# Four weight sums of each seven-product group: vector adds replaced by accumulating transfers issued from GpSimd, with other signs and another order of the products

## The chip, the cores and the metric

The kernel runs on one core of a Trainium2 chip. The metric is device time in microseconds, from launch to end. All arithmetic is fp32 in meaning: each matrix product runs on TensorE as three float32r products of a high and a low part (high times high, high times low, low times high).

## The reference, cut to what matters

One inference step of a two-layer encoder over 512 prompt tokens and 8 x 16 sample tokens, 640 tokens in all. Layer 0 mixes with selected sparse attention, layer 1 with an SSD (Mamba-2) recurrence, and each layer ends in a squared-ReLU MLP:

```python
def sqrelu_mlp(h, w_up, w_down):
    a = jax.nn.relu(h @ w_up)
    return (a * a) @ w_down
# in trunk, for each of the 2 layers:
    x = x + out.astype(x.dtype)
    x = x + sqrelu_mlp(rmsnorm(x, norm_ffn[i]), mlp_w_up[i], mlp_w_down[i]).astype(x.dtype)
```

`w_up` is 1024 x 4096 and `w_down` 4096 x 1024. The change touches only the product with `w_down`, in both layers.

## The kernel before, in words

The tokens stand along the free dimension in two halves of TH = 320 columns, the features along the 128 partitions. TensorE is fed by two stages: ScalarE copies a 128x512 weight tile to its high part in float32r (`weight_hi`, line 1395, tiles HT/HTx), and VectorE subtracts it from the source for the low part (`weight_lo`, line 1406, tiles LT/LTx). HT has a ring of 5 tiles and LT a ring of 6, so a high part may be written once the product five before it is done, a low part once the product six before it is done. Both engines work through the products in the order in which TensorE takes them.

The MLP of a layer runs in 4 quarters of the 4096 hidden features. A quarter has 8 pairs, numbered g: four "up" pairs and then four "down" pairs. A pair is one 128-wide column block at distance 512 with its partner, and its weights are four quarters A11, A12, A21, A22 of 128x4x128 fp32 (256 KB each) that SyncE loads (`load_quarter`, line 1350) into one of two sets of raw tiles: RW for even g, RWx for odd g. An up pair, and a down pair of the last quarter, does four products of 24 matmuls. A down pair of the first three quarters is done by Winograd's form of Strassen's scheme on a 2x2 split (rows of weights by halves of tokens): seven products of 12 matmuls (`down_pe`, line 1490) in place of eight. These are the seven-product groups: 3 quarters x 4 pairs x 2 layers = 24.

Seven products need four sums of weight quarters, S1 = A21 + A22, S2 = S1 - A11, S3 = A11 - A21, S4 = A12 - S2, and four sums of hidden blocks, T1 to T4. Before, VectorE forms the weight sums in `weight_sum` (lines 1371, 1374, 1377, 1379) in the low-part tile of the product that will use them (LF and LFx are fp32 views of LT and LTx); `weight_hi` and `weight_lo` then read them there. The products stand in the order A11, S1, S2, S4, S3, A12, A22 (`DNW`), each with its hidden block (`DNB`). Each result lies in one of four PSUM banks, and VectorE adds it into its accumulator (`take`, lines 1700 and 1702) before the bank's next use four products later. `down_dve` gives VectorE's fixed order: take product 0, low part of product 3, take product 1, low part of product 4, and so on, with the sums for the next pair between them. The products' low parts are thus made one to two products ahead.

The last up pair of a quarter is followed at once by the first down pair, whose hidden blocks are still being made: relu (line 1518, VectorE), square (line 1523, ScalarE), the sums T1 to T4 (lines 1535 to 1546, VectorE), high parts HH (line 1571, ScalarE) and low parts HL (line 1579, VectorE). TensorE waits for the block of this last pair only before the last three of the 12 matmuls of each product (`k == 3`).

GpSimd adds squares for the norms (`chunk_pool`, lines 254 and 257) ahead of an MLP and at its end, and has nothing to do in between. SyncE issues its transfers strictly in order. A raw quarter is loaded again once its last reader of two pairs before is done.

Of the kernel before, what the change touches and what calls it, by code (L numbers as in the profile page):

```python
# [85 lines left out]
def build(nc, A, O, S):  # L86
# [311 lines left out]
    wi_out = sem("wi_stored"); wi_col = sem("wi_columns_landed")  # L398
# [9 lines left out]
    vs_out = sem("new_values_stored")  # L408
# [847 lines left out]
    SUMS = ("S1", "S2", "S4", "S3")  # L1256
    SUM_OF = {"S1": ("A21", "A22"), "S2": ("A11",), "S4": ("A12",), "S3": ("A11", "A21")}
# [93 lines left out]

    def load_pair(sp, g):
# [3 lines left out]
        else:  # L1356
            w, r, c = A["mlp_w_down"][layer], 1024 * q, P * j
        src = {"A11": w[r:r + 512, c:c + P], "A12": w[r + 512:r + 1024, c:c + P],
               "A21": w[r:r + 512, c + 512:c + 512 + P], "A22": w[r + 512:r + 1024, c + 512:c + 512 + P]}
        for name in ("A11", "A12", "A21", "A22") if in_rows(g) else ("A21", "A22", "A11", "A12"):  # L1360
            load_quarter(sp, g, name, src[name])

    def weight_sum(dve, g, s):
        n, m = op_of(g, s), 4 * downs(g)
        for name in SUM_OF[s]:
            t, count = raw_tile(g, name)
            dve.wait_ge(sw_in[t], count)
        wait_l(dve, n)
        out = LF[l_tile(n)]
        if s == "S1":  # L1370
            dve.tensor_tensor(out, raw_quarter(g, "A21"), raw_quarter(g, "A22"), ALU.add).then_inc(sw_sum, 1)
        elif s == "S2":
            dve.wait_ge(sw_sum, m + 1)
            dve.tensor_tensor(out, LF[l_tile(op_of(g, "S1"))], raw_quarter(g, "A11"), ALU.subtract).then_inc(sw_sum, 1)
        elif s == "S4":
            dve.wait_ge(sw_sum, m + 2)
            dve.tensor_tensor(out, raw_quarter(g, "A12"), LF[l_tile(op_of(g, "S2"))], ALU.subtract).then_inc(sw_sum, 1)
        else:
            dve.tensor_tensor(out, raw_quarter(g, "A11"), raw_quarter(g, "A21"), ALU.subtract).then_inc(sw_sum, 1)

    def weight_source(n):
        w = weight(n)
        return raw_quarter(pair_of(n), w) if w[0] == "A" else LF[l_tile(n)]

    def weight_hi(act, n, end):
# [6 lines left out]
        else:  # L1392
            act.wait_ge(sw_sum, 4 * downs(g) + SUMS.index(w) + 1)
# [3 lines left out]
    def weight_lo(dve, n, end):  # L1397
        if n >= end:
            return
        g, w = pair_of(n), weight(n)  # L1400
        dve.wait_ge(sw_hi, n + 1)
        if w[0] == "A":
            wait_l(dve, n)
        elif w in ("S1", "S2"):
            dve.wait_ge(sw_sum, 4 * downs(g) + SUMS.index(w) + 2)
# [69 lines left out]
    def down_pe(pe, g):  # L1475
        n0, first = op0(g), g % 8 == 4
        for i in range(7):
# [8 lines left out]
            for k in range(4):  # L1486
                if first and k == 3:
                    pe.wait_ge(h_lo, split_count(g - 1, HSEQ[1][i]))
# [1767 lines left out]
```

## Time and profile before

| what | value |
|---|---|
| median of 3 runs | 1828.74 us (1828.14 to 1831.5) |
| the profiled execution's own time | 1829.13 us |
| its span | 1827.2 us |
| TensorE busy | 1795.8 us, 98% |
| VectorE busy | 1261.6 us, 69% |
| ScalarE busy | 797.6 us, 44% |
| GpSimd busy | 311.0 us, 17% |
| transfers | 178.39 MB, mean 98 GB/s |
| granted TensorE clock | full throughout |

The busy share of TensorE is made of pipelined matmuls: one lasts about 309 ns, but in the MLP a new one starts about every 147 ns. The cadence of the starts, not the length of one, gives the length of a product. Times within a stage are microseconds from the start of the span.

### The profile page before, as it was taken

What the parts mean: (1) busy time and instruction counts of PE and PEld (TensorE: products, weight loads), DVE (VectorE), ACT (ScalarE), POOL (GpSimd) and SP (SyncE); (2) the same over time, 40 slices, a digit from 0 to 9 for tenths busy, and PEclk for the clock granted to TensorE, in tenths of its full rate; (3) what the DMA queues carried; (4) which work ended last, traced back from release to release, by engine and by line L of the source; (5) the groups of instructions that cost most, each with busy time, mean ns of one, the idle gap of its engine ahead of it and who ended that gap; (6) DMA issues with size and microseconds to landing.
All of it is one profiled execution on the core that took longest, in us unless ns stands there. A gap on an engine that the chain in (4) does not pass through costs nothing.

```text
span 1827.2 us, 34864 instructions
## 1 busy us (share of the span) xinstructions
PE 1795.8 (98%) x13097; PEld 1698.6 (93%) x13097; DVE 1261.6 (69%) x2352; ACT 797.6 (44%) x1412; POOL 311.0 (17%) x351
## 2 busy tenths in 40 slices
PE   8999989999999999999999999999999999999998
PEld 7887657999999999999999999998999999999998
DVE  4498966458586685458788888888535867758554
ACT  4223765334343433436544655456333434334332
POOL 0003653200000000113343343422020000000001
PEclk9999999999999999999999999999999999999999
DMA  6382145322323132213444334444333231322321
GB/s 160 74 131 72 43 119 145 93 81 70 92 63 101 53 110 75 78 48 111 139 136 138 106 120 123 145 140 158 109 93 91 69 94 53 116 64 71 98 65 58
DMA packets 310866, 178.39 MB, mean 98 GB/s; under 512 B 39056, under 2 KB 303344, under 8 KB 309712
## 3 DMA queue, kind: packets, MB, share of 16 engines
q1 hardware_dynamic: 307904, 173.49, 33.6%
q10 hardware_dynamic: 2832, 3.15, 0.5%
q8 instruction: 85, 1.39, 0.3%
q14 instruction: 45, 0.37, 0.1%
HBM read 156.43 MB, written 19.99 MB: 97 GB/s over the span
## 4 chain that ended last, share of the span: by engine, by line
PE 77%; DVE 4%; issue 2%; ACT 2%; DMA 1%; SPq 0%; DVEq 0%; ACTq 0%
PE psum L1444 28%; PE psum L203 26%; PE psum L1490 15%; PE psum L618 1%; PE psum L622 1%; PE psum L582 1%; PE psum L569 1%; DMA KP<-cache_k 1%; PE psum L594 1%; ACT HH L1571 1%; PE psum L563 0%; PE psum L605 0%; PE psum L551 0%; PE psum L1466 0%; PE psum L2659 0%
## 5 line engine op out<-in xcount | busy, mean ns | idle before, releaser
L203 PE MATMUL psum<-b2H,WH 128*128 128x320 f32 x896 | 213.8, 320 | 1.2 <-DVE b2L L1250 0.7
L203 PE MATMUL psum<-b2H,WL 128*128 128x320 f32 x896 | 204.0, 309 | 0.0
L203 PE MATMUL psum<-b2L,WH 128*128 128x320 f32 x896 | 203.8, 309 | 0.0
L1444 PE MATMUL psum<-b2H,HT 128*128 128x320 f32 x816 | 186.2, 309 | 0.0
L1444 PE MATMUL psum<-b2L,HT 128*128 128x320 f32 x816 | 186.0, 309 | 0.0
L191 ACT ACTIVATE WH<-W 128x1024 fp32r<-128x1024 f32 x89 | 94.0, 1056 | 193.1 <-PE psum L203 182.8
L1490 PE MATMUL psum<-HH,HT 128*128 128x320 f32 x544 | 168.6, 310 | 1.3 <-DVE HL L1579 1.3
L1490 PE MATMUL psum<-HL,HT 128*128 128x320 f32 x544 | 168.6, 310 | 0.0
L203 PEld LDWEIGHTS psum<-b2H,WH 128*128 128x128 f32 x896 | 146.3, 188 | 11.2 <-issue 8.4
L1444 PE MATMUL psum<-b2H,LT 128*128 128x320 f32 x672 | 153.1, 309 | 0.0
L203 PEld LDWEIGHTS psum<-b2L,WH 128*128 128x128 f32 x896 | 149.8, 188 | 0.0
L203 PEld LDWEIGHTS psum<-b2H,WL 128*128 128x128 f32 x896 | 149.5, 188 | 0.0
L1518 DVE SCALAR_TENSOR_TENSOR HF<-psum,RS 128x640 f32<-128x640 f32 (+1 forms) x70 | 53.1, 766 | 135.2 <-PE psum L1444 129.1
L195 DVE TENSOR_TENSOR WL<-W,WH 128x1024 fp32r<-128x1024 f32 x89 | 131.0, 1472 | 21.7 <-ACT WH L191 21.4
L254 POOL COPY ACC<-SQ 128x640 f32<-128x640 f32 x4 | 4.3, 1069 | 819.4 <-ACT SQ L241 764.0
L1490 PE MATMUL psum<-HH,LT 128*128 128x320 f32 x448 | 138.8, 310 | 0.0
L1444 PEld LDWEIGHTS psum<-b2L,HT 128*128 128x128 f32 x816 | 136.4, 188 | 0.0
L1444 PEld LDWEIGHTS psum<-b2H,HT 128*128 128x128 f32 x816 | 136.3, 188 | 0.0
L1523 ACT ACTIVATE HF<-HF 128x640 f32<-128x640 f32 (+1 forms) x70 | 48.5, 693 | 189.9 <-DVE HF L1518 189.9
L203 PE MATMUL psum<-b1H,WH 128*128 128x320 f32 (+1 forms) x512 | 120.4, 316 | 0.8 <-DVE b1L L245 0.8
L203 PE MATMUL psum<-b1H,WL 128*128 128x320 f32 (+1 forms) x512 | 116.7, 309 | 0.3 <-DVE WL L195 0.3
L203 PE MATMUL psum<-b1L,WH 128*128 128x320 f32 (+1 forms) x512 | 116.4, 309 | 0.0
(422 smaller groups left out, 4300.5 us busy)
## 6 DMA issues: line engine op xcount, KB each, us to landing
W<-ssm_w_in SPq DMA_DIRECT2D x96, 256.0 KB, 3.1
RW<-mlp_w_up SPq DMA_DIRECT2D x64, 256.0 KB, 3.0
RWx<-mlp_w_up SPq DMA_DIRECT2D x64, 256.0 KB, 3.2
RW<-mlp_w_down SPq DMA_DIRECT2D x64, 256.0 KB, 3.0
RWx<-mlp_w_down SPq DMA_DIRECT2D x64, 256.0 KB, 3.1
bc<-scratch_acs SPq DMA_DIRECT2D x8, 1280.0 KB, 7.7
W<-attn_w_in SPq DMA_DIRECT2D x32, 256.0 KB, 3.8
prev<-state_ssm SPq DMA_DIRECT2D x16, 512.0 KB, 5.6
```

Of the source, the lines that this page charges most:

```text
L191: act.activation(WH[:, b.slot], W[:, b.slot], ACT.Copy).then_inc(w_hi, 1)
L195: dve.tensor_tensor(WL[:, b.slot], W[:, b.slot], WH[:, b.slot].bitcast(F32), ALU.subtract).then_inc(w_lo, 1)
L203: last = pe.matmul(psum[0:m, b.out + h, 0:TH], w[:, b.slot, k, 0:m], r[:, k, h * TH:(h + 1) * TH], start=(n == 0 and i == 0), stop=(n == K ...
L569: last = pe.matmul(bank(4, 1024, 2)[:, 256 * t:256 * t + 256], Btok[:, t * P:(t + 1) * P], xddt[:, :, t * P:(t + 1) * P], start=True, stop ...
L582: last = pe.transpose(bank(6, 1024, 2)[:, b * P:(b + 1) * P], prev[:, p, b], ident)
L594: last = pe.matmul(psum[:, 4 + i, 0:256], xddt[r, p, SEQ:T], Bx[r, 2 * i:2 * i + 2].rearrange("p b n -> p (b n)"), start=True, stop=True)
L618: pe.matmul(bank(6, T, 2)[64 * h:64 * h + 64, t * P:(t + 1) * P], xdt[:, p, t * P + 64 * h:t * P + 64 * h + 64], Wm[:, 2 * p + h, t * P:(t ...
L622: pe.matmul(psum[:, 4, (t - 1) * P:t * P], ST[:, t - 1, p * P:(p + 1) * P], C2[:, t * P:(t + 1) * P], start=True, stop=True)
L1444: last = pe.matmul(psum[:, row_bank(g, i // 2) + h, 0:TH], w[:, k], x, start=(kx == 0 and c == 0), stop=(kx == 7 and c == 2))
L1490: last = pe.matmul(down_bank(g, i), w[:, k], x[:, DNB[i], k], start=(k == 0 and c == 0), stop=(k == 3 and c == 2))
L1518: dve.scalar_tensor_tensor(t, src, 0.0, rs, ALU.max, ALU.mult).then_inc(h_rl, 1)
L1523: act.activation(t, t, ACT.Square).then_inc(h_sq, 1)
```

## The change

The four sums are now made in the raw tiles by accumulating transfers: the DMA reads a weight quarter from HBM again and adds it to what lies in the raw tile. Such a transfer can only add, so A11 and A12 enter with the opposite sign (the rows of the output that this negates are accumulated negated, and `take`, `unmix` and `combine` are adapted), and the sums become S1 = A21 + A22, S2 = S1 + A11, S4 = S2 + A12, all in A21's tile, and S3 = A11 + A21 in A11's tile. A sum overwrites its source, so an accumulation waits until the low part of the tile's last user is done. The order of the products is S1, A11, A12, S2, A22, S3, S4. Two counters, one for S1 and S3, one for S2 and S4, tell when they have landed.

```diff
-    DNW = ("A11", "S1", "S2", "S4", "S3", "A12", "A22")
-    DNB = (0, 1, 2, 5, 3, 4, 6)
+    DNW = ("S1", "A11", "A12", "S2", "A22", "S3", "S4")
+    DNB = ("T1", "B11", "B21", "T2", "T4", "T3", "B22")
...
+    SUM_IN = {"S1": "A21", "S2": "A21", "S4": "A21", "S3": "A11"}
+    ADDED = {"S1": "A22", "S2": "A11", "S4": "A12", "S3": "A21"}
...
-            if in_rows(before) or name != "A21":
-                sp.wait_ge(sw_lo, op_of(before, name) + 1)
-            if not in_rows(before):
-                sp.wait_ge(sw_sum, 4 * downs(before) + {"A22": 1, "A12": 3, "A11": 4, "A21": 4}[name])
+            last = name if in_rows(before) else {"A21": "S4", "A11": "S3"}.get(name, name)
+            sp.wait_ge(sw_lo, op_of(before, last) + 1)
...
+    def weight_sum(pool, g, s):
         if s == "S1":
-            dve.tensor_tensor(out, raw_quarter(g, "A21"), raw_quarter(g, "A22"), ALU.add).then_inc(sw_sum, 1)
...
+            t, count = raw_tile(g, "A21")
+            pool.wait_ge(sw_in[t], count)
         else:
-            dve.tensor_tensor(out, raw_quarter(g, "A11"), raw_quarter(g, "A21"), ALU.subtract).then_inc(sw_sum, 1)
+            pool.wait_ge(sw_lo, op_of(g, {"S2": "S1", "S3": "A11", "S4": "S2"}[s]) + 1)
+        if sum_count(g, s) > 16:
+            pool.wait_ge(sum_sem(s), sum_count(g, s) - 16)
+        pool.dma_start(raw_quarter(g, SUM_IN[s]), quarter(g, ADDED[s]).rearrange("(k p) c -> p k c", p=P),
+                       accum_op=ALU.add).then_inc(sum_sem(s), 16)
...
-    HSEQ = (("B11", "T1", "T2_T3", "B21_B22_T4"), ("B11", "T1", "T2", "B22", "T3", "B21", "T4"))
+    HSEQ = (("B11", "T1", "T2_T3", "B21_B22_T4"), ("B11", "T1", "B21", "T2", "T4", "T3", "B22"))
...
     def mlp_pool(pool, layer):
         for i in range(KC):
             chunk_pool(pool, 2 * layer + 1, i)
+        for g in range(32 * layer, 32 * layer + 32):
+            if not in_rows(g):
+                for s in ("S1", "S2", "S3", "S4"):
+                    weight_sum(pool, g, s)
         for i in range(KC - layer):
             chunk_pool(pool, 2 * layer + 2, i)
```

The diff also renames a counter of the attention stage (`wi_out` merged into `vs_out`), which moves no instruction.

VectorE at the start of a quarter's first down pair, before (T1F is T1, HF and HL the hidden blocks and their low parts, LF and LFx the sums, Y and xT the accumulators):

```order
L1535 TENSOR_TENSOR T1F<-HF 128x320
L1579 TENSOR_TENSOR HL<-HF,HH 128x320
L1579 TENSOR_TENSOR HL<-T1F,HH 128x320
L1377 TENSOR_TENSOR LFx_184<-RW_175,LFx_183 128x512
L1518 SCALAR_TENSOR_TENSOR HF<-psum,RS 128x320 x2
L1406 TENSOR_TENSOR LTx_181<-LFx_183,HT_177 128x512
L1539 TENSOR_TENSOR HF<-HF,T1F 128x320
L1379 TENSOR_TENSOR LF_180<-RW_175 128x512
L1544 TENSOR_TENSOR HF<-HF 128x320
L1546 TENSOR_TENSOR HF<-HF 128x320
L1700 COPY Y_172<-psum 128x320
L1579 TENSOR_TENSOR HL<-HF,HH 128x320
```

and the same place now:

```order
L1528 TENSOR_TENSOR T1F<-HF 128x320
L1572 TENSOR_TENSOR HL<-HF,HH 128x320
L1572 TENSOR_TENSOR HL<-T1F,HH 128x320
L1511 SCALAR_TENSOR_TENSOR HF<-psum,RS 128x320 x2
L1399 TENSOR_TENSOR LTx_180<-RW_175,HT_177 128x512
L1532 TENSOR_TENSOR HF<-HF,T1F 128x320
L1537 TENSOR_TENSOR HF<-HF 128x320
L1539 TENSOR_TENSOR HF<-HF 128x320
L1691 TENSOR_TENSOR xT<-psum,xT 128x320
L1572 TENSOR_TENSOR HL<-HF,HH 128x320
L1399 TENSOR_TENSOR LTx_181<-RW_175,HTx 128x512
```

The sums of lines 1377 and 1379 are gone from between the hidden blocks' steps; the first single block whose low part follows is now B21, which needs no sum, where it was T2.

GpSimd in the MLP, now (two down pairs of one quarter; nothing stood there before; RW_175 and RWx are the two sets of raw tiles):

```order
L1375 DMA RW_175<-mlp_w_down 128x4x128 [waits weight_sums_1_3,quarter_landed0]
L1375 DMA RW_175<-mlp_w_down 128x4x128 [waits weight_sums_2_4,quarter_lo]
L1375 DMA RW_175<-mlp_w_down 128x4x128 [waits weight_sums_1_3,quarter_lo]
L1375 DMA RW_175<-mlp_w_down 128x4x128 [waits weight_sums_2_4,quarter_lo]
L1375 DMA RWx<-mlp_w_down 128x4x128 [waits weight_sums_1_3,quarter_landed4]
L1375 DMA RWx<-mlp_w_down 128x4x128 [waits weight_sums_2_4,quarter_lo]
L1375 DMA RWx<-mlp_w_down 128x4x128 [waits weight_sums_1_3,quarter_lo]
L1375 DMA RWx<-mlp_w_down 128x4x128 [waits weight_sums_2_4,quarter_lo]
```

They stand in one queue, S1, S2, S3, S4 of a pair and then S1 of the next, so the next pair's S1 is behind this pair's S4, which waits for the low part of S2.

## Rows read from the trace of the kernel before

**Rows 1.** The page: TensorE in its list of busy times.
```profile
PE 1795.8 (98%) x13097; PEld 1698.6 (93%) x13097; DVE 1261.6 (69%) x2352; ACT 797.6 (44%) x1412; POOL 311.0 (17%) x351
```

**Rows 2.** Busy time by stretch: the four down pairs of three quarters.
```profile
core 0: us, PE busy (x) PEld busy (x) DVE busy (x) ACT busy (x) POOL busy (x), PEclk, DMA share, GB/s
417.90:468.00 50.10, 49.90 (x339) 49.47 (x339) 42.23 (x81) 20.23 (x37) 0.00 (x0) 1.00 0.31 90
524.00:574.00 50.00, 49.76 (x339) 49.34 (x337) 42.38 (x81) 20.42 (x37) 0.00 (x0) 1.00 0.31 89
1549.00:1599.00 50.00, 50.00 (x342) 50.00 (x342) 38.41 (x72) 17.16 (x29) 0.00 (x0) 1.00 0.36 106
```

**Rows 3.** Who kept TensorE idle before line 1490: us, times.
```profile
  DVE HL L1579: 4.2, 12
```

**Rows 4.** Timeline of TensorE: the stall in the third product of a quarter.
```profile
start us, us, engine line op out<-in xcount [idle before <-releaser]
422.58 0.31 PE L1490 MATMUL psum<-HH,LTx 128*128 128x320 f32 x1
423.09 0.41 PE L1490 MATMUL psum<-HH,HT 128*128 128x320 f32 x1 [0.20 <-DVE HL L1579]
423.34 0.31 PE L1490 MATMUL psum<-HL,HT 128*128 128x320 f32 x1
```

**Rows 5.** Timeline of VectorE, same place: start, duration, instruction.
```profile
418.35 0.68 DVE L1377 TENSOR_TENSOR LFx<-RW,LFx 128x512 f32<-128x512 f32 x1
418.95 0.88 DVE L1518 SCALAR_TENSOR_TENSOR HF<-psum,RS 128x320 f32<-128x320 f32 x2
420.75 0.69 DVE L1379 TENSOR_TENSOR LF<-RW 128x512 f32<-128x512 f32 x1
422.55 0.48 DVE L1579 TENSOR_TENSOR HL<-HF,HH 128x320 fp32r<-128x320 f32 x1
422.95 0.69 DVE L1406 TENSOR_TENSOR LTx<-LFx,HTx 128x512 fp32r<-128x512 f32 x1
```

**Rows 6.** Timeline of VectorE in the second pair: takes four products apart.
```profile
436.35 0.49 DVE L1700 COPY Y<-psum 128x320 f32<-128x320 f32 x1 [0.66 <-PE psum L1490]
443.41 0.49 DVE L1702 TENSOR_TENSOR xT<-psum,xT 128x320 f32<-128x320 f32 x1
```

**Rows 7.** One VectorE sum; one high part; one low part (ns min/median/max in the last two).
```profile
L1379 DVE TENSOR_TENSOR LF<-RWx 128x512 f32<-128x512 f32 x8 | 5.5, 689 | 0.0
...
L1395 ACT ACTIVATE HT<-RW x90: 612/632/639, 353.1 to 1777.0; 128x512 fp32r<-128x512 f32 x90
...
L1406 DVE TENSOR_TENSOR LT<-RW,HT x56: 678/682/2069, 362.6 to 1784.7; 128x512 fp32r<-128x512 f32 x56
```

**Rows 8.** The page: transfers by line, KB each, us from issue to landing.
```profile
RW<-mlp_w_down SPq DMA_DIRECT2D x64, 256.0 KB, 3.0
...
bc<-scratch_acs SPq DMA_DIRECT2D x8, 1280.0 KB, 7.7
...
prev<-state_ssm SPq DMA_DIRECT2D x16, 512.0 KB, 5.6
...
KP<-cache_k SPq DMA_DIRECT2D x8, 512.0 KB, 5.1
VP<-cache_v SPq DMA_DIRECT2D x8, 512.0 KB, 3.9
```

**Rows 9.** The page: SyncE's transfers, packets, MB, share of 16 engines.
```profile
q1 hardware_dynamic: 307904, 173.49, 33.6%
```

**Rows 10.** Timeline of SyncE's queue: loads of four quarters, start and duration.
```profile
391.37 2.26 SPq L1350 DMA_DIRECT2D RW<-mlp_w_down  x4
405.45 2.07 SPq L1350 DMA_DIRECT2D RWx<-mlp_w_down  x4
```

**Rows 11.** GpSimd's copy of 128x640 in the norms: ns min/median/max.
```profile
L254 POOL COPY ACC<-SQ x4: 937/1088/1162, 312.8 to 1764.5; 128x640 f32<-128x640 f32 x4
```

More of the change, by code:

```diff
@@ new lines, in quarter, with load_pair, sum_sem, sum_count @@
+        r, c = r + 512 * (name[2] == "2"), c + 512 * (name[1] == "2")
+        return w[r:r + 512, c:c + P]
+    def load_pair(sp, g):
+        for name in ("A11", "A12", "A21", "A22") if in_rows(g) else ("A21", "A11", "A12", "A22"):
+            load_quarter(sp, g, name, quarter(g, name))
+    def sum_sem(s):
+        return sw_13 if s in ("S1", "S3") else sw_24
+    def sum_count(g, s):
+        return 16 * (2 * downs(g) + (1 if s in ("S1", "S2") else 2))
+    def weight_sum(pool, g, s):
+        if s == "S1":
+            t, count = raw_tile(g, "A21")
+            pool.wait_ge(sw_in[t], count)
+        else:
+            pool.wait_ge(sw_lo, op_of(g, {"S2": "S1", "S3": "A11", "S4": "S2"}[s]) + 1)
[3 more added lines that the diff above has]
+                       accum_op=ALU.add).then_inc(sum_sem(s), 16)
@@ L1381, in weight_source @@
     def weight_source(n):
         w = weight(n)
-        return raw_quarter(pair_of(n), w) if w[0] == "A" else LF[l_tile(n)]
+        return raw_quarter(pair_of(n), SUM_IN.get(w, w))
     def weight_hi(act, n, end):
@@ L1487, in down_pe @@
                 if first and k == 3:
-                    pe.wait_ge(h_lo, split_count(g - 1, HSEQ[1][i]))
+                    pe.wait_ge(h_lo, split_count(g - 1, DNB[i]))
                 for c, (w, x) in enumerate(((HT[h_tile(n)], HH), (HT[h_tile(n)], HL), (LT[l_tile(n)], HH))):
-                    last = pe.matmul(down_bank(g, i), w[:, k], x[:, DNB[i], k], start=(k == 0 and c == 0),
+                    last = pe.matmul(down_bank(g, i), w[:, k], x[:, HB[DNB[i]], k], start=(k == 0 and c == 0),
                                      stop=(k == 3 and c == 2))
@@ L1510, in squares @@
     def squares(g, what):
-        return relus(g) + 1 + (("11_12", "22", "21") if g % 4 == 3 and g % 32 < 24 else ("11_12", "21_22")).index(what)
+        return relus(g) + 1 + (("11_12", "21", "22") if g % 4 == 3 and g % 32 < 24 else ("11_12", "21_22")).index(what)
     def relu(dve, g, what):
@@ L1649, in up_dve @@
         relu(dve, g, "11_12")
-        if j == 3 and not rows:
-            weight_sum(dve, g + 1, "S1")
-            weight_sum(dve, g + 1, "S2")
         if not first:
@@ L1668, in up_dve @@
             hidden_lo(dve, g, "T1")
-            weight_sum(dve, g + 1, "S4")
     def x_half(d, h):
@@ L1729, in down_act @@
         if j == 0:
-            square(act, h, "22")
+            square(act, h, "21")
         weight_hi(act, n + 3, end)
         if j == 0:
-            square(act, h, "21")
-            hidden_hi(act, h, "T2")
+            square(act, h, "22")
+            hidden_hi(act, h, "B21")
         weight_hi(act, n + 4, end)
         if j == 0:
-            hidden_hi(act, h, "B22")
+            hidden_hi(act, h, "T2")
         weight_hi(act, n + 5, end)
         if j == 0:
-            hidden_hi(act, h, "T3")
+            hidden_hi(act, h, "T4")
         weight_hi(act, n + 6, end)
         if j == 0:
-            hidden_hi(act, h, "B21")
-            hidden_hi(act, h, "T4")
+            hidden_hi(act, h, "T3")
+            hidden_hi(act, h, "B22")
         weight_hi(act, n + 7, end)
@@ L1775, in down_dve @@
         j, n, h = g % 4, op0(g), g - 1
-        ahead = j < 3
         if j == 0:
+            relu(dve, h, "21")
             relu(dve, h, "22")
-            relu(dve, h, "21")
         else:
@@ L1792, in down_dve @@
         if j == 0:
-            hidden_lo(dve, h, "T2")
+            hidden_lo(dve, h, "B21")
         weight_lo(dve, n + 3, end)
@@ L1797, in down_dve @@
         if j == 0:
-            hidden_lo(dve, h, "B22")
+            hidden_lo(dve, h, "T2")
         weight_lo(dve, n + 4, end)
```

71 lines of the change are left out of this document (19 added, 52 removed).

## The prediction

> **What bounds the kernel now.** I read the busy times first: TensorE is busy 1795.8 of 1827.2 us, VectorE 69% [rows 1]. Then the table by stretch over the down pairs, the only place that the change touches: TensorE 49.8 to 50.0 of 50 us, VectorE 38 to 42, GpSimd idle [rows 2]. So a faster VectorE gives back only what TensorE waits for. The view of line 1490 says how much: it stood 4.2 us behind the low parts of hidden blocks, in 12 pieces, two in each of the six quarters that have seven-product groups [rows 3]. In the timeline the matmuls start 0.147 us apart, but one starts at 423.09 after 422.58 and the next 0.25 later: about 0.46 us lost, in the third product of the quarter, whose block T2 got its low part at 422.55 to 423.03 [rows 4, 5]. The rest of the 31 us of idle time lies outside the edit.
>
> The unit of everything below is a product. Two takes four products apart start at 436.35 and 443.41 [rows 6]: 7.06/4 = 1.765 us a product, 12.35 us a pair, 49.4 us for four pairs.
>
> **What it removes.** 4 sums x 24 pairs = 96 VectorE adds of 0.69 us [rows 7], 66 us of VectorE's time. It pays only in the stall. At the quarter's start the add of line 1377 (begins 418.35, the next row 0.60 later) delays the relus, and that of line 1379 (420.75) the blocks behind it [rows 5]. Without the first, and without S1 and S2 ahead of it, the relus begin at about 418.1, when the last up product is out, rather than 418.95. The third product now uses B21, which needs no sum and no second square: relu 21 and relu 22, a low part of a weight, the sums T2, T4, T3 and the take come first, then its low part. From rows 5, less 0.85 for the start and 0.60 for line 1379, plus 0.5 because T2's sum now waits for the second square on ScalarE, it ends at about 422.1. TensorE asks for it at its tenth matmul, 417.9 + 2 x 1.765 + 9 x 0.147 = 422.75. T2 is asked for one product later, at 424.5, and T4, T3 and B22 later still, each one product behind the take ahead of it. So I take the whole 4.2 us as gone; that is the ceiling of the gain.
>
> The permutation itself costs nothing: the count of matmuls is the same, and the changed signs are the same instructions with another operation. The raw tile A21 is now released by S4's low part, about five products later than by the sum. SyncE's loads, strictly behind each other, then go out some 15 us before the pair needs them in place of 25 to 40 (today's: 391.37 for the pair that starts at 417.9 [rows 10]); a load takes 3.0 us [rows 8], so this is hidden.
>
> **What it adds.** 96 accumulating transfers of 256 KB from GpSimd. Call L the time from the moment its wait is met to the moment ScalarE sees the sum landed, and G the time that GpSimd is occupied by issuing one. A sum then passes through a high part (0.63) and a low part (0.68) [rows 7], with hops 1.35 us, before TensorE may use it. These are in series, since each sum overwrites the last: S2 is issued after S1's low part, S4 after S2's, and the next pair's S1 stands behind S4 in GpSimd's queue. In a steady pair that loop is S2 landed (L), high and low (1.35), S4 issued (G), the next S1 landed (L), high and low (1.35): 2L + G + 2.7 us. TensorE needs 12.35. Behind a waiting high part stand, on ScalarE, all later high parts, A22's and S3's too; behind a waiting low part, on VectorE, the takes, and TensorE needs the bank four products on. So nothing else can be done meanwhile.
>
> Over one quarter: the first pair's S1 is early (its quarters are loaded 26 us ahead [rows 10]) and so is S2. The chain begins when S2's low part of the first pair ends, about 422.7 - 0.1 = 422.6 (the row at 422.95 moved by the same shifts, to 422.0, and 0.69 long). It ends when product 7 of the fourth pair may start: S4, then S1, S2 of pair two, three and four, then S4 of pair four. With the first S4 only issued (G), that is seven landings, three issues in between and seven steps of 1.35: 7L + 3G + 9.45. On TensorE's own schedule that product starts at 417.9 + 27 x 1.765 = 465.55, 42.95 us after 422.6. The loss of a quarter is **7L + 3G - 33.5** us where positive, and there are six quarters.
>
> L is shown by no row. From below: a plain load of the same quarter lands 3.0 us after its issue. From above: 1280 KB take 7.7. An accumulation reads 256 KB from HBM and 256 KB of its destination, so its nearest rows are the reads of 512 KB: 5.1 and 5.6, with one of 3.9 [rows 8]. I take 5.3. G: SyncE spends 2.07/4 = 0.52 us on an issue [rows 10]; GpSimd writes the 512 row descriptors in software, and a pass of it over 128x640 takes 1.09 us [rows 11]. Bounds 0.5 and 3, I take 1.1. Loss: 7 x 5.3 + 3 x 1.1 - 33.5 = 6.9 us a quarter, 41.4 in six. **Sum: 41.4 - 4.2 = +37.2 us.** Against the profiled execution's 1829.13 us (span 1827.2) that is 1866.3; its time is 0.4 above the median shown, so against the median 1865.9. I say **1866 us**.
>
> The Trainium skill (DMA: Bandwidth & Descriptors, Anatomy of one DMA) puts a GpSimd-issued transfer at about 2.0 us plus its bytes over 436 GB/s: an estimate of 2.6 us for 256 KB. The plain load here takes 3.0 us from SyncE, more than the page's sum; by the page's price L would be under 4 even with a second read, and the sum would be the first rival's. The same page (SWDGE vs HWDGE vs iDMA) has the descriptors built by a program on GpSimd; no run shows yet what that costs for 512 pieces of 512 B.
>
> **Rivals.**
> *The landings fit.* If 7L + 3G is at most 33.5, so L up to 4.3 at G = 1.1, nothing is late and only the stall's end is left: 1828.7 - 4.2 = 1824.5 at best. For it: 3.0 us for the plain load, 3.9 for one kind of 512 KB. Against: the margin over a plain load is 1.3 us for another read of the destination, the software issue and the traffic. This is the case on the other side; it decides at L = 4.3.
> *The loads get in the way.* SyncE issues four quarters in 2.07 us [rows 10]. A packet costs 0.336 x 16 x 1827/307904 = 0.032 us of one engine [rows 9], a quarter of 512 packets over 16 engines 1.02 us, so a burst holds the engines 4 us. It is now released by S4's low part, exactly when the next S1 and S2 are in flight. If six of the seven landings become 1 us longer: 6 us a quarter, +36: 1902. For it: both share the 16 engines. Against: they are only 31% busy [rows 2].
> The Trainium skill (DMA: Bandwidth & Descriptors, Queues, rings and completion order) has each engine switch between queues packet by packet, which is how such a burst would stretch a landing.
> *GpSimd's issue is the bound.* With G = 3 and L = 7.7, the loss is 53.9 + 9 - 33.5 = 29.4 a quarter, 176 in all, less 4.2: 2001. From G = 3.1 on, four issues alone outlast a pair. For it: software writes 512 pieces; against: nothing in the trace.
> *The sums hide but the stall stays*, because B21 is no earlier than T2 was: 1829. It would need 0.65 us more on the path to 422.1.
>
> **How the numbers follow.** About 3.7 us (0.2%) is what a measurement of this kernel can tell from no change. The forecast's case (landings of 4.7 to 6 us, +5 to +60): 0.40. The loads in the way (+60 to +116): 0.20. Issue bound or slower: 0.11. Landings fit or nearly: 0.29, of which the gain passes 3.7 us only when the stall goes entirely and nothing else is late: 0.09 faster, 0.20 the same. Slower is then 0.40 + 0.20 + 0.11 = 0.71. The range runs from 1824.5 to 1945 (L = 6.5, G = 2.5: 19.5 a quarter, +113, about 1942); the likeliest case's own is 1834 to 1889.
>
> **What would show it.** Right: line 1490 of TensorE waits for low parts of S2, S1 and S4 in the second to fourth pair of a quarter and not in the first; ScalarE's high parts of the raw tiles wait for landings from GpSimd; a quarter's four down pairs take 50 + 6.9 us; each issue-to-landing is 5 us or more; the wait for HL in the third product is gone. Wrong: landings under 4.3 us and 49.5 us a quarter (the first rival), a granted clock below full after the stalls, or landings that are short alone and long beside SyncE's bursts.

## The result and the profile after

The changed kernel takes 1897.8 us (median of 4 runs, 1894.12 to 1901.07), the kernel before on the same chip 1830.03 us (4 runs): a ratio of 1.0368 (95% interval 1.0355 to 1.038), 68 us slower. The forecast was slower, 1866 us, in a range up to 1945. So the sign and the mechanism came out, and the size was 37 us forecast against 68 measured, above the 1834 to 1889 us of the case that was called likeliest. The profiled execution has a span of 1895.6 us against 1827.2.

The busy times of the page show no engine that became the bound. VectorE lost 58.6 us of work against [rows 1], and only GpSimd gained much, 124.5 us, while the span grew by 68.4:

```profile
PE 1815.3 (96%) x13097; PEld 1707.7 (90%) x13097; DVE 1203.0 (63%) x2256; ACT 791.4 (42%) x1412; POOL 435.5 (23%) x447
```

The chain that ended last now holds transfers (12%) and time in which instructions were issued (13%), where before TensorE had 77% of it and transfers 1%:

```profile
PE 57%; issue 13%; DMA 12%; DVE 2%; ACT 1%; POOL 1%; SPq 0%; POOLq 0%; DVEq 0%; ACTq 0%
```

The table by stretch over the first and the last quarter's four down pairs answers to [rows 2]. What took 50 us takes 63.6 and 60.0, with 337 matmul rows in each (339 before), and GpSimd is busy with issues for 17 of them:

```profile
418.10:481.70 63.60, 54.24 (x337) 52.28 (x336) 33.07 (x65) 19.18 (x36) 16.86 (x13) 0.95 0.66 114
...
1707.40:1767.40 60.00, 51.72 (x337) 49.20 (x336) 32.97 (x65) 19.18 (x36) 16.88 (x13) 1.00 0.69 120
```

From the first matmul of a quarter's seven-product groups to the last, the six quarters take 63.61, 61.07, 60.90, 61.98, 59.68 and 60.01 us, 61.21 in the mean, against 49.84 before. Six times 11.4 is 68: all of the loss is here. Who kept TensorE idle before the matmuls of the down pairs (line 1483 now; us, times) answers to [rows 3]:

```profile
  DVE LT L1399: 70.8, 58
  DVE LTx L1399: 27.7, 25
  DVE HL L1572: 15.0, 12
```

This view counts a stall twice, once for the matmul and once for the load of its weights, which starts at the same time. The page of before has the matmuls' share of [rows 3]:

```profile
L1490 PE MATMUL psum<-HH,HT 128*128 128x320 f32 x544 | 168.6, 310 | 1.3 <-DVE HL L1579 1.3
```

The other 2.9 of the 4.2 us are the weight loads', in the same six stalls. In the changed kernel the matmuls have 43.7 of the 98.5 us behind the low parts of weights, and 6.7 of the 15.0 behind those of hidden blocks, in six stalls.

VectorE is the engine named, but it is only the messenger. The view of ScalarE's waits (tile, releaser, us, times, longest) shows that its high parts wait for the landings:

```profile
ACT HT L1392 <- DMA RWx<-mlp_w_down: 110.6, 42, 8.2
ACT HT L1392 <- DMA RW<-mlp_w_down: 91.4, 24, 6.7
```

The transfers by line answer to [rows 8], the queues to [rows 9], and the view of line 1375 gives GpSimd's issues (ns, min/median/max) and their landings (us):

```profile
q1 hardware_dynamic: 307904, 173.49, 32.5%
q0 software_dynamic: 50688, 25.17, 10.8%
...
RW<-mlp_w_down POOLq DMA_DIRECT2D x48, 256.0 KB, 4.7
RWx<-mlp_w_down POOLq DMA_DIRECT2D x48, 256.0 KB, 5.5
```

```profile
L1375 POOL DMA_DIRECT2D RW<-mlp_w_down x48: 1273/1282/1844, 394.8 to 1744.3; - x48
...
DMA to landing us min/median/max: 4.1/5.1/8.3
```

GpSimd's timeline in the first quarter is the chain itself: S4 and the next S1 leave together, then S2 and S3 together, and each group waits for the one before.

```profile
423.77 1.28 POOL L1375 DMA_DIRECT2D RW<-mlp_w_down  x1 [9.49 <-DVE LTx L1399]
424.52 1.84 POOL L1375 DMA_DIRECT2D RWx<-mlp_w_down  x1
432.16 2.59 POOL L1375 DMA_DIRECT2D RWx<-mlp_w_down  x2 [5.79 <-DVE LT L1399]
441.50 1.28 POOL L1375 DMA_DIRECT2D RWx<-mlp_w_down  x1 [6.75 <-DMA RWx<-mlp_w_down]
442.25 1.84 POOL L1375 DMA_DIRECT2D RW<-mlp_w_down  x1
449.18 2.59 POOL L1375 DMA_DIRECT2D RW<-mlp_w_down  x2 [5.09 <-DVE LTx L1399]
457.57 1.28 POOL L1375 DMA_DIRECT2D RW<-mlp_w_down  x1 [5.80 <-DMA RW<-mlp_w_down]
458.32 1.85 POOL L1375 DMA_DIRECT2D RWx<-mlp_w_down  x1
467.65 2.59 POOL L1375 DMA_DIRECT2D RWx<-mlp_w_down  x2 [7.48 <-DVE LTx L1399]
474.07 1.30 POOL L1375 DMA_DIRECT2D RWx<-mlp_w_down  x1 [3.83 <-DMA RWx<-mlp_w_down]
```

ScalarE beside it: the high part of the first pair's S4 starts 4.6 us after its issue, and the high parts of two hidden blocks (HH, T3 and B22) stand behind it.

```profile
421.87 0.45 ACT L1564 ACTIVATE HH<-HF 128x320 fp32r<-128x320 f32 x1
428.35 0.63 ACT L1392 ACTIVATE HT<-RW 128x512 fp32r<-128x512 f32 x1 [6.02 <-DMA RW<-mlp_w_down]
428.88 0.81 ACT L1564 ACTIVATE HH<-HF 128x320 fp32r<-128x320 f32 x2
...
439.85 1.15 ACT L1392 ACTIVATE HT<-RWx 128x512 fp32r<-128x512 f32 x2 [8.22 <-DMA RWx<-mlp_w_down]
```

SyncE's loads answer to [rows 10]. They now go out in bursts of four, just while S2 of the second and third pair (issued at 432.16 and 449.18) and S1 of the fourth (458.32) are under way:

```profile
430.49 3.25 SPq L1346 DMA_DIRECT2D RW<-mlp_w_down  x4
447.40 2.02 SPq L1346 DMA_DIRECT2D RWx<-mlp_w_down  x4
459.30 5.07 SPq L1346 DMA_DIRECT2D RW<-mlp_w_up  x4
```

### The profile page after: what moved, and what is told of

It is laid out like the page before. It is cut to its first block, busy times and chain, and to the rows that moved or that the text cites. A ratio compares the mean times of both kernels' runs of the same rounds, so it can differ in the third digit from the quotient of the medians.

```text
span 1895.6 us, 34838 instructions
## 1 busy us (share of the span) xinstructions
PE 1815.3 (96%) x13097; PEld 1707.7 (90%) x13097; DVE 1203.0 (63%) x2256; ACT 791.4 (42%) x1412; POOL 435.5 (23%) x447
## 3 DMA queue, kind: packets, MB, share of 16 engines
q0 software_dynamic: 50688, 25.17, 10.8%
## 4 chain that ended last, share of the span: by engine, by line
PE 57%; issue 13%; DMA 12%; DVE 2%; ACT 1%; POOL 1%; SPq 0%; POOLq 0%; DVEq 0%; ACTq 0%
PE psum L203 25%; PE psum L1437 23%; DMA RWx<-mlp_w_down 6%; DMA RW<-mlp_w_down 5%; PE psum L618 1%; PE psum L622 1%; PE psum L582 1%; PE psum L569 1%; DMA KP<-cache_k 1%; PE psum L1483 1%; PE psum L594 1%; PE psum L551 0%; PE psum L563 0%; PE psum L605 0%; POOL RW L1375 0%
## 5 line engine op out<-in xcount | busy, mean ns | idle before, releaser
L1483 PE MATMUL psum<-HH,HT 128*128 128x320 f32 x544 | 174.9, 321 | 39.7 <-DVE LT L1399 28.5
L1375 POOL DMA_DIRECT2D RW<-mlp_w_down x48 | 65.3, 1395 | 429.5 <-DMA RW<-mlp_w_down 243.1
L203 PEld LDWEIGHTS psum<-b2H,WH 128*128 128x128 f32 x896 | 146.3, 188 | 11.2 <-issue 8.4
L1392 ACT ACTIVATE HT<-RWx 128x512 fp32r<-128x512 f32 x134 | 81.6, 626 | 164.0 <-DMA RWx<-mlp_w_down 110.6
L1483 PEld LDWEIGHTS psum<-HH,HT 128*128 128x128 f32 x544 | 104.6, 192 | 49.9 <-DVE LT L1399 35.4
L1392 ACT ACTIVATE HT<-RW 128x512 fp32r<-128x512 f32 x130 | 79.0, 622 | 136.9 <-DMA RW<-mlp_w_down 91.4
```

The source lines that it names most:

```text
L203: last = pe.matmul(psum[0:m, b.out + h, 0:TH], w[:, b.slot, k, 0:m], r[:, k, h * TH:(h + 1) * TH], start=(n == 0 and i == 0), stop=(n == K ...
L1375: pool.dma_start(raw_quarter(g, SUM_IN[s]), quarter(g, ADDED[s]).rearrange("(k p) c -> p k c", p=P), accum_op=ALU.add).then_inc(sum_sem(s) ...
L1392: act.activation(HT[h_tile(n)], weight_source(n), ACT.Copy).then_inc(sw_hi, 1)
L1483: last = pe.matmul(down_bank(g, i), w[:, k], x[:, HB[DNB[i]], k], start=(k == 0 and c == 0), stop=(k == 3 and c == 2))
```

## The experiments

Times are medians, and ratios are against the kernel before on the same chip (medians 1829.73, 1829.95, 1830.65 and 1829.64 us in the four groups below). "Quarter" is the mean of the six lengths as above. A landing, in what follows, is the time from the issue of a sum to the start of the high part that reads it, so it contains the issue. Where landings of one kind are given without a range, they are means over the six quarters. e1, e2, e3 and e7 leave out or cut transfers, so their sums are wrong and only their times count.

### e1: is it the accumulation?

```diff
-        pool.dma_start(raw_quarter(g, SUM_IN[s]), quarter(g, ADDED[s]).rearrange("(k p) c -> p k c", p=P),
-                       accum_op=ALU.add).then_inc(sum_sem(s), 16)
+        pool.dma_start(raw_quarter(g, SUM_IN[s]), quarter(g, ADDED[s]).rearrange("(k p) c -> p k c", p=P)).then_inc(sum_sem(s), 16)
```

> The changed kernel with its 96 transfers from GpSimd as plain copies (the additions are left out; same bytes from HBM, same waits, same queue). In the changed kernel the seven landings in series of a quarter average about 6.0 us, and a packet takes 65 ns of an engine against 32 for a load. If the second read of the accumulation makes them long: 32 ns a packet, landings near 3.6 us, the chain 7 x 3.6 + 3 x 0.75 + 7 x 1.65 + 1.2 = 40.2 us is shorter than TensorE's 42.95, time 1824 to 1828. If it is the issue in software: 1.28 us of GpSimd each as before, landings still 4.5 us and more, time 1850 to 1880.

Measured: 1841.10 us, ratio 1.006 (1.0042 to 1.0079), quarter 51.75 us. The landings are 3.2 us alone (S4), 3.7 to 4.4 for S1, and 5.1 and 5.5 for S2 of the second and third pair, which still share the engines with SyncE's loads; the seven of the chain average 4.1. From its page:

```profile
q0 software_dynamic: 7680, 25.17, 4.4%
...
RW<-mlp_w_down POOLq DMA_DIRECT2D x48, 256.0 KB, 3.5
RWx<-mlp_w_down POOLq DMA_DIRECT2D x48, 256.0 KB, 3.7
```

The same bytes go in 7680 packets instead of 50688, 80 in place of 528 a transfer. From the shares, a transfer holds 0.044 x 16 x 1839.6/96 = 13.5 us of one engine's time, 0.84 us of all 16; the accumulating one 0.108 x 16 x 1895.6/96 = 34.1, or 2.1 us of all 16. Waits and order are unchanged, and 57 of the 68 us are gone. So the price of the accumulation itself makes most of the loss: with plain copies in the same chain, the kernel is 11 us slower than the one before. The time lies between the two expectations, because the landings average 4.1 us and not the 3.6 reckoned with.

### e2: without S3's transfer

```diff
-                for s in ("S1", "S2", "S3", "S4"):
+                for s in ("S1", "S2", "S4"):
...
```

> The changed kernel without S3's transfer (the addition of A21 to A11 is left out, the product uses A11): 72 transfers. S3 is issued 0.8 to 1.2 us behind S2 and so shares the engines with it. If neighbours make the landings long: S2's goes from 5.7 us on average to about 4.6, three of them in the chain of a quarter, 3.3 us a quarter, 20 in all: about 1877. If a landing is as long as it is by itself: within 4 us of 1897.

Measured: 1891.09 us, ratio 1.0334 (1.0315 to 1.0353), quarter 60.37. The landings of S2 are 6.2, 5.8 and 4.5 us in the second to fourth pair, where they were 6.7, 5.6 and 4.5. A miss, 14 us above the expectation of a lighter S2: S3, issued 1.0 us behind S2, is hardly what makes S2 late.

### e3: lighter loads from SyncE

```diff
-        sp.dma_start(raw_quarter(g, name), src.rearrange("(k p) c -> p k c", p=P)).then_inc(sw_in[t], 16)
+        part = slice(0, 1) if before >= 32 * (g // 32) and not in_rows(before) else slice(0, 4)
+        sp.dma_start(raw_quarter(g, name)[:, part], src.rearrange("(k p) c -> p k c", p=P)[:, part]).then_inc(sw_in[t], 16)
```

> The changed kernel with the loads that SyncE issues during the down pairs (raw quarters of the third and fourth down pair and the first two up pairs of the next quarter) cut to a quarter of their bytes; the rest of each tile keeps old data. If SyncE's bursts make the landings long: S1 of the fourth pair falls from 7.3 us to 5.5 and S2 of the second pair from 6.6 to 5.5, some 3 to 4 us a quarter, 18 to 24 in all: about 1876. If they don't matter: within 4 us of 1897.

Measured: 1872.69 us, ratio 1.0233 (1.0214 to 1.0252), quarter 56.58. S2 lands in 4.46, 4.56 and 4.39 us, whatever pair it is in. The bursts of SyncE are worth 25 us.

### e4: signs and order alone, the sums on VectorE

From the changed kernel, GpSimd's `weight_sum` becomes VectorE's, called where the kernel before had it, in the raw tiles:

```diff
+    def weight_sum(dve, g, s):
...
+        if s == "S3":
+            dve.tensor_tensor(raw_quarter(g, "A11"), a21, raw_quarter(g, "A22"), ALU.subtract).then_inc(sw_13, 1)
         else:
...
+            dve.tensor_tensor(a21, a21, q, ALU.add).then_inc(sum_sem(s), 1)
```

> Signs, order of the products and of the hidden blocks as in the changed kernel, but the four sums on VectorE, in place in the raw tiles (S1 = A21 + A22, S2 = S1 + A11, S3 = S2 - A22, S4 = S2 + A12), nothing from GpSimd. If the transfers are the whole loss and the order takes away the wait in the third product: 1825 to 1827, line of TensorE without the 4.2 us behind HL. If the order gives nothing: 1829 to 1831. If VectorE becomes too full in the first down pair: above 1831.

Measured: 1828.16 us, ratio 0.9991 (0.9982 to 1.0), quarter 49.56, between the two expectations. The wait for hidden blocks is gone from line 1489, and what is left is in one place, around the sixth product of a quarter:

```profile
  DVE LT L1405: 0.9, 6
  DVE LTx L1405: 0.3, 2
```

From the start of the fifth product to that of the sixth (S3) pass 2.00 us, to the next 1.87, where TensorE's own pace is 1.77, since the adds of S3 and S4 (0.69 us each) now stand between the low parts of the first pair.

### e5: hidden blocks ahead of S4 on ScalarE

```diff
-
-        weight_hi(act, n + 6, end)
-        if j == 0:
...
+
+        weight_hi(act, n + 6, end)
```

> The changed kernel with the high parts of the hidden blocks T3 and B22 ahead of the high part of S4 in ScalarE's order of a quarter's first down pair. In the changed kernel TensorE stands 15.0 us behind HL in 12 pieces, because T3's high part is queued behind S4's, which waits for S4's landing. If this wait is a loss of its own: the 15 us go and the time falls by 10 to 15, to about 1885. If the chain of landings sets the quarter's end anyway: the wait before HL goes, but a longer one before the low parts takes its place, and only the 0.5 us by which S1's low part of the second pair is held up comes back in each quarter: 1893 to 1897.

Measured: 1890.63 us, ratio 1.033 (1.0315 to 1.0346), quarter 59.68, also between the two expectations. No wait for HL is left, but the others grew from 98.5 to 101.1 us:

```profile
  DVE LT L1399: 72.9, 65
  DVE LTx L1399: 28.2, 27
```

### e6: other order of the loads

```diff
-        for name in ("A11", "A12", "A21", "A22") if in_rows(g) else ("A21", "A11", "A12", "A22"):
+        after_down = g % 32 >= 2 and not in_rows(g - 2)
+        for name in ("A12", "A22", "A11", "A21") if after_down else ("A11", "A12", "A21", "A22") if in_rows(g) else ("A21", "A11", "A12", "A22"):
```

> The changed kernel with SyncE's load order behind a down pair changed from the one led by A21 (released last, by S4's low part) to A12, A22, A11, A21, the order in which the tiles come free; same bytes. With the same loads at a quarter of their bytes the time was 1872.7, so the bursts cost 25 us. If it is their bunching in front of S1 and S2: two of four loads now go out before S4's landing, and 8 to 15 us come back: 1883 to 1890. If they cost wherever they lie: within 4 us of 1897, since S4 and S1 are then slowed in place of S2.

Measured: 1913.43 us, ratio 1.0459 (1.0443 to 1.0475), quarter 63.57, slower than the change by 16 us: a miss, since neither expectation had it slower. SyncE's timeline shows the four loads of a pair spread over 12 us:

```profile
420.61 11.85 SPq L1346 DMA_DIRECT2D RW<-mlp_w_down  x4
436.00 11.70 SPq L1346 DMA_DIRECT2D RWx<-mlp_w_down  x4
```

S2 of the second and third pair now lands in 4.65 and 4.75 us; but S1 takes 6.9 to 7.3 in every pair. What the loads cost was moved from S2 to S1.

### e7: half of each sum

```diff
-        pool.dma_start(raw_quarter(g, SUM_IN[s]), quarter(g, ADDED[s]).rearrange("(k p) c -> p k c", p=P),
+        pool.dma_start(raw_quarter(g, SUM_IN[s])[:, 0:2], quarter(g, ADDED[s]).rearrange("(k p) c -> p k c", p=P)[:, 0:2],
```

> The changed kernel with each of the 96 accumulations over half of the tile (k = 0 and 1; the other half of each sum is left out): 128 KB each. A packet of an accumulation holds an engine for 65 ns, 32 packets each 2.1 us. If an undisturbed landing (4.5 us) is mostly a fixed part plus that: it falls by about 1.05 to 3.4, the issue from 1.28 to about 0.7, and the time to 1830 to 1840. If the landing is nearly all fixed: 4.2 and more, time above 1865.

Measured: 1848.18 us, ratio 1.0097 (1.0079 to 1.0115), quarter 53.12, 8 us above the expectation. A transfer of 128 KB that accumulates lands in 3.35 us alone, as expected, but S2 beside the loads takes 5.4 and 5.3 us in the second and third pair, and an issue still holds GpSimd for 1.20 us, not 0.7.

### e8: the sums on GpSimd's own adder

```diff
-        pool.dma_start(raw_quarter(g, SUM_IN[s]), quarter(g, ADDED[s]).rearrange("(k p) c -> p k c", p=P),
-                       accum_op=ALU.add).then_inc(sum_sem(s), 16)
+        pool.tensor_tensor(a21, a21, q, ALU.add).then_inc(sum_sem(s), 1)
```

> Signs and order as in the changed kernel, the same waits and the same queue of four sums on GpSimd, but each as a tensor_tensor of GpSimd in place in SBUF (S3 = S2 - A22), no transfers. GpSimd's add of 128x640 takes 1.85 us in the trace of before, so one of 128x512 about 1.5. If the loss is the latency of a landing in a chain of seven: 7 x 1.5 + 7 x 1.65 = 22 us against TensorE's 43, no stall, 1825 to 1828. If the chain through GpSimd's queue is bad whatever stands in it: above 1840. If GpSimd and VectorE hinder each other at SBUF: VectorE's low parts over 0.75 us and a time of 1830 to 1840.

Measured: 1834.94 us, ratio 1.0024 (1.0014 to 1.0035), quarter 50.83, in the range of the third expectation. The chain of sums fits, since an add takes 1.4 us in place of a landing. But the two engines slow each other. GpSimd's timeline in the first quarter, and VectorE's at the same time:

```profile
425.23 1.29 POOL L1382 TENSOR_TENSOR RW<-RW 128x512 f32<-128x512 f32 x1 [9.35 <-DVE LTx L1405]
426.47 1.53 POOL L1382 TENSOR_TENSOR RWx<-RWx 128x512 f32<-128x512 f32 x1
```

```profile
424.41 0.68 DVE L1405 TENSOR_TENSOR LTx<-RW,HTx 128x512 fp32r<-128x512 f32 x1
425.01 0.48 DVE L1695 COPY Y<-psum 128x320 f32<-128x320 f32 x1
425.41 1.45 DVE L1578 TENSOR_TENSOR HL<-HF,HH 128x320 fp32r<-128x320 f32 x1
426.79 1.76 DVE L1405 TENSOR_TENSOR LT<-RW,HT 128x512 fp32r<-128x512 f32 x1
```

A low part of a hidden block takes 1.45 us instead of 0.48, one of a weight 1.76 instead of 0.68. The Trainium skill (SBUF — State Buffer, Who interferes with whom) has VectorE and GpSimd lock each other out where a VectorE instruction reads two inputs from SBUF and GpSimd reads there too. The trace agrees: each of the two rows beside an add is longer by about what the add has left to run.

### e9: e4 with the adds of the first pair one low part later

The edit against e4:

```diff
-        weight_sum(dve, g, "S3")
+        if j:
+            weight_sum(dve, g, "S3")
...
-        weight_sum(dve, g, "S4")
+        weight_sum(dve, g, "S4" if j else "S3")
...
+        if j == 0:
+            weight_sum(dve, g, "S4")
```

> The kernel with the sums on VectorE in place (1828.2 us), with S3 and S4 of a quarter's first pair one low part later in VectorE's order. There the fifth and sixth products took 2.00 and 1.87 us in place of 1.77: the low part of A22 stood behind S3's sum. If this is all that is left of the stall: 0.33 us a quarter back, 2 us in all, about 1826. If the wait only moves to another block: within 1 us of 1828.2.

Measured: 1832.59 us, ratio 1.0011 (1.0002 to 1.002), quarter 50.34. A miss: the sixth product, S3, now starts 2.78 us after the fifth where e4 had 2.00. Its sum is the one that was moved back, so here it was the sum itself that was late, and not the low parts beside it.

### e10: two sums by transfer, two by VectorE

```diff
+                for s in ("S1", "S3"):
+                    pool_sum(pool, g, s)
...
+        weight_sum(dve, g + 1, "S2")
...
+        weight_sum(dve, g, "S4")
```

> S1 and S3 by accumulating transfers from GpSimd, S2 and S4 by VectorE in place: 48 transfers, none of them behind another sum's landing but for S1 of the next pair, which stands behind S3's issue. If the loss came from the landings standing in series: S3 is issued 0.6 us before the pair starts, lands after 4.5 to 5.7, passes its high and low part in 1.65 and is wanted at 8.8; S1 has 6 us to spare: no stall, VectorE freed of 48 adds: 1825 to 1828. If SyncE's bursts push single landings beyond 7 us: up to 1 us in 18 pairs, 1830 to 1845. If accumulating transfers cost TensorE time by themselves: near 1860.

Measured: 1836.76 us, ratio 1.0036 (1.0022 to 1.0049), quarter 50.9. Twenty-one products of a quarter start at TensorE's own pace; the twenty-second, S1 of the fourth pair, starts 3.0 to 3.6 us after the one before it in place of 1.77. In GpSimd's timeline its transfer is the row at 448.57:

```profile
443.40 1.28 POOL L1387 DMA_DIRECT2D RW<-mlp_w_down  x1 [6.45 <-DVE LTx L1411]
448.57 1.28 POOL L1387 DMA_DIRECT2D RWx<-mlp_w_down  x1 [3.88 <-DMA RW<-mlp_w_down]
```

It waits for no data. The time lies in the range expected for bursts of loads, but what held TensorE is this: S1 and S3 share a counter, and GpSimd keeps the next issue back until the last has landed, so that the count can't be mistaken.

### e11: e10 with a counter of its own for S3

```diff
-    sw_13 = sem("weight_sums_1_3"); sw_24 = sem("weight_sums_2_4"); ...
+    sw_13 = sem("weight_sums_1_3"); sw_24 = mk0; sw_3 = sem("weight_sums_3"); ...
...
-        return sw_13 if s in ("S1", "S3") else sw_24
+        return {"S1": sw_13, "S3": sw_3}.get(s, sw_24)
```

(`mk0` is a counter of the first attention stage that is at rest by then; VectorE's two sums go on counting from its last value, which freed one.)

> As e10 (S1 and S3 by accumulating transfers, S2 and S4 by VectorE in place), but S3 has a counter of its own, so that S1 of the next pair is no longer issued only when S3 has landed. My theory: e10's one wait of 1.2 to 1.9 us a quarter (S1 of the fourth pair, issued late behind S3's landing) was made by the shared counter alone; without it a quarter's four down pairs take 49.5 us, VectorE loses the HL wait as in e4, and the time is 1825 to 1828. Rival: the transfer beside SyncE's burst is late anyway (landings up to 6 us even when issued early enough), or the accumulations hold up what VectorE and ScalarE read; then the wait in the fourth pair stays at 1 us or more and the time stays at 1832 to 1837.

Measured: 1824.48 us (9 runs, 1824.27 to 1826.31), ratio 0.9973 (0.9963 to 0.9983). Same place in GpSimd's timeline: the two go out together, the second 4.6 us earlier than before.

```profile
443.19 1.28 POOL L1387 DMA_DIRECT2D RW<-mlp_w_down  x1 [9.41 <-DVE LTx L1411]
443.94 1.84 POOL L1387 DMA_DIRECT2D RWx<-mlp_w_down  x1
```

The landings in the view of line 1387:

```profile
DMA to landing us min/median/max: 4.1/4.6/6.1
```

The view of the down pairs' matmuls names nobody who kept TensorE idle, and all six quarters take 49.17 to 49.23 us. The shortest a quarter can be is therefore 49.18, and the kernel before, at 49.84, lost 0.65 in each, 3.9 us in six. This kernel beats the one before by 0.27% and the changed one by 3.8%.

The pair e10 and e11 also isolates what one accumulation costs the next. S1 of the third pair, issued by itself in e10, lands in 4.2 to 4.5 us; issued 0.75 us behind S3 in e11, in 5.3 to 5.8, while that S3 takes 4.4 to 5.0.

### e12: e4 again, beside e11

> The kernel of e4 once more (signs and order of the products changed, all four sums by VectorE in place), on the same chip as e11, so that the two can be set beside each other and beside the kernel before. Theory: the HL wait is worth about 1.7 us, so 0.999 again, 1827.5 to 1829. Rival: e4's 0.9991 was within its noise and the permutation gains nothing: 1.000, 1829.5 to 1831.

Measured: 1828.41 us, ratio 0.999 (0.9981 to 0.9999): e4 stands, and e11 is 3.9 us below it on the same chip. The quarters account for 2.1 of that (49.55 and 49.20); where the rest lies is not shown.

## Why the prediction was right in direction and short in size

**The chain of landings holds.** The prediction's loss is a sum of seven landings, three issues and seven steps, less the time that TensorE needs. Read off the first quarter above: from the issue at 423.77, S1 leaves 0.75 later, then landings of 5.44, 7.70, 5.28, 6.74, 7.68, 4.55 and 4.55 (41.9 in all), two more offsets of 0.75, and steps of 12.0 in all, which ends at 480.0. That is the end of S4's low part in the fourth pair, and 480.0 is where the last product starts. No other wait is needed to reach it. Over the kernels that keep the chain, the same sum with each one's own mean landings gives:

| kernel | seven landings, us | loss by the sum | measured loss a quarter |
|---|---|---|---|
| changed | 39.8 | 11.8 | 12.0 |
| e2, no S3 | 39.3 | 11.3 | 11.2 |
| e5, hidden blocks first | 38.6 | 10.7 | 10.5 |
| e3, light loads | 35.1 | 7.2 | 7.4 |
| e6, loads spread | 40.8 | 12.8 | 14.4 |
| e7, half sums | 30.9 | 2.9 | 3.9 |
| e1, plain copies | 29.0 | 1.0 | 2.6 |

The loss by the sum is the landings, plus 2.25 for three issues, 12.05 for seven steps and 0.7 for the later start, less the prediction's 42.95; the constants come from the changed kernel; the measured one is against 49.18. The landings are those of each kernel's own trace, so the table tests the path and not their size. The last two rows are low because in them the end of the chain is not its latest point against TensorE's own pace (1.765 us a product): that is the low part of S1 of the fourth pair in e7, 3.6 us late in the mean, and that of S2 of the third in e1, 2.2. For e6, 1.6 us are missing; its seven steps took 13.2 us instead of 12.05, which is 1.2 of them.

**Where 6.9 a quarter became 11.8.** (1) Landings, the term L: 39.8 in place of 7 x 5.3, +2.7. (2) Steps, the mis-sized term that the prediction took as harmless: it reckoned high part, low part and hops at 1.35. High part to the end of the low part is already 1.36 in every steady pair, and the hop to the next issue comes on top: 1.65, and 2.2 after the first S1, whose low part stands behind others. That is 12.05 (12.0 to 12.1 in the quarters read off) in place of 9.45, +2.6. (3) The chain begins 0.7 later than 422.6 + 0.2 for the shifted quarter. (4) The issue: GpSimd is held for 1.28 us, but the next transfer leaves 0.75 after the last, so G in the chain is 0.75 and not 1.1, -1.05. Together +4.95 on 6.9. The chosen L of 5.3 was a fair mean for a wrong reason, which is luck: it was taken from reads of 512 KB and meant a landing by itself, while the measured mean is 5.7 (39.8/7) beside other transfers. An accumulation alone lands in about 4.5 us, S4's and S2's value in e3 and in the fourth pair, and seven of those are 31.5. The loads add 4.7 (39.8 against 35.1 in e3). The other 3.6 is company, which the prediction did not reckon with: S1 always leaves 0.75 us behind an S4, and even in e3 it takes 5.5 us in the second and third pair and 6.2 in the fourth; e10 and e11 show the same difference for one transfer. With the 4.5 that L meant, the prediction's own formula gives 31.5 + 3.3 - 33.5 = 1.3 a quarter, and with the 4.2 taken off +3.6 us in all, which it called no change: so its direction, too, leans on an L that was too large for what it meant. The case's own bounds were off as well: landings of 4.7 to 6 us give +12 to +67 by its formula at G = 1.1, not +5 to +60.

**The rival "the loads get in the way" was right beside the forecast.** It said six landings longer by 1 us, 1902 in all, and its sum is nearer to 1897.8 than the forecast's; its sign, landings short alone and long beside bursts, is in the trace, and the sign of 5 us or more for each landing is not. Yet 1902 came so close by other terms than its own: it had 36 us for the loads, where e3 gives 28 (6 x 4.7), and the steps and the company make up the rest. S2 of the second pair takes 6.7 us beside a burst of SyncE and 4.5 in e3; S1 of the fourth pair 7.3 and 6.2. Together the bursts cost 4.7 us a quarter in the landings and 4.6 in its length. They come where the prediction said, upon S4's low part, but its packet price [rows 9] was that of a load, 32 ns. An accumulating packet of 512 B holds an engine for 0.108 x 16 x 1895.6/50688 = 65 ns, so both together held the 16 engines for 66% of the stretch, where the rival had thought of 31%. The cure by order in e6 shows the limit of that reading: spreading the loads moved the cost from S2 to S1.

**"The landings fit" failed at its own threshold,** L = 4.3 (4.0 with the steps and issues as measured): even alone, 4.5 is too much, and e3, with hardly any loads, still loses 7.4 us a quarter. e1 shows that it would very nearly have held for a plain transfer.

**The gain was there, and was not gained, and its size came out by luck.** The prediction read 4.2 us in 12 pieces, two a quarter; it is one stall a quarter, counted twice. By the starts of the matmuls the third product of before takes 2.26 to 2.38 us instead of 1.76 and the fourth 1.86, which makes up most of the 0.65 a quarter that e11 wins back, 3.9 in all. That 4.2 and 3.9 agree is chance. The third product hardly waits any more, as forecast: VectorE ends B21's low part at 422.88, later than the 422.1 forecast and just before the matmul that needs it, at 422.97.

```profile
422.00 0.48 DVE L1691 TENSOR_TENSOR xT<-psum,xT 128x320 f32<-128x320 f32 x1
422.40 0.48 DVE L1572 TENSOR_TENSOR HL<-HF,HH 128x320 fp32r<-128x320 f32 x1
```

But the wait for HL grew from 4.2 to 15.0 us [rows 3], both counted twice. It is another wait, in the sixth product, where TensorE stood as follows:

```profile
429.92 0.42 PE L1483 MATMUL psum<-HH,HT 128*128 128x320 f32 x1 [1.27 <-DVE HL L1572]
```

The high parts of T3 and B22 stand behind S4's on ScalarE, and S4's waits for its landing. The prediction had looked at who waits behind a weight, and not at the hidden blocks in that queue. e5 takes this wait away, and its quarters are 1.5 us shorter: 1.1 of that is in the landings (S2 of the second pair 5.7, where it was 6.7) and 0.4 in the steps (11.7 against 12.05), both terms of the chain, so the wait was no loss besides it. Why the landings are shorter there is not shown. Of the 3.9 us, e4 has less than half (1.7, since in-place adds cost a new 0.36 a quarter), and e11 all.

**The clock.** The prediction named a granted clock below full after the stalls as a sign against it, and there is one. After a stretch in which TensorE was busy 0.74 of 4 us, it was granted 0.65 of 2.4 GHz in the mean of the next, so at 1.2 GHz for most of it; and once more later:

```profile
438.00:442.00 4.00, 0.74 (x3) 0.74 (x4) 1.49 (x3) 1.70 (x3) 0.50 (x1) 0.92 0.59 81
442.00:446.00 4.00, 4.00 (x21) 4.00 (x20) 1.70 (x4) 0.08 (x1) 2.09 (x2) 0.65 0.72 88
...
458.00:462.00 4.00, 4.00 (x19) 4.00 (x18) 1.77 (x4) 0.00 (x0) 2.17 (x2) 0.57 0.66 99
```

It explains little. The chain above has no step of TensorE in it, and the two quarters in which the clock stayed at 1.00 took 59.7 and 60.0 us, in the mean still 10.7 above 49.18. The slow products lie in time that TensorE would have waited anyway. That is argued from the chain; no run held the clock up.

## What to carry to other kernels

Before handing an engine's work to a transfer, count how many of them stand in series between two points whose distance another engine fixes, with the hop from each completion to the next issue in every link. Here seven landings of 4.5 us or more and seven steps of 1.7 had to fit in 43 us, and the work removed, 66 us of an engine at 69%, could be worth 3.9 at most. The form that won (e11) gives only S1 and S3 to transfers, each kind on its own counter, and breaks the series by adding S2 and S4 on an engine: one landing and one add of 0.69 us a link, where there were two landings. Where two transfers share a counter, look for the wait that this adds: it cost e10 10 us against e11 by the spans (1833.0 and 1823.2) and 12 by the medians (on two chips, whose kernels before differ by 1.0). And count the company: of two accumulations that leave together, the second lands 1 us later.

## What the runs showed of the hardware

- An accumulating transfer of 256 KB in pieces of 512 B landed in 4.5 us alone, a plain one issued by GpSimd in 3.2, one by SyncE in 3.0 to 3.3. It occupied the 16 engines 2.1 us, against 0.84 for the plain one, whose pieces had been joined: 80 packets in place of 528. The plain one occupied GpSimd 0.75 us for the issue, the accumulating one 1.28.
- The Trainium skill (DMA: Bandwidth & Descriptors, Anatomy of one DMA) has about 2.0 us plus bytes over 436 GB/s for a transfer issued by GpSimd, an estimate of 2.6 us for 256 KB; the plain landing of 3.2 us measured for one here is above it, and the accumulating one of 4.5 further above.
- A second transfer issued by GpSimd left 0.75 us after the first although the first kept it busy for 1.28 (423.77 and 424.52). It also landed later: one accumulation (S1 of the third pair) took 4.2 to 4.5 us by itself in e10 and 5.3 to 5.8 in e11, 0.75 us behind another.
- Beside a burst of four loads from SyncE an accumulation took 6.7 us in the mean (S2 of the second pair), against 4.5 with the loads cut to a quarter (e3). In e10, S1 of the fourth pair, by itself but for a burst that began 0.9 us after it, took 6.1.
- Beside an add of GpSimd, VectorE's two-input instructions took 1.45 and 1.76 us in place of 0.48 and 0.68; its copy from PSUM, which the first add overlaps by 0.26 us, kept 0.48.
